# The first two weight units of a decoder trunk in two half passes over chunk 0, with three low parts made on GpSimd

### Which function is being tuned?

```python
h = layer_norm(x, ln_in_g, ln_in_b)                 # x: (1, 2048, 1024) f32
proj = h @ w_in                                     # 1024 x 2048: [pool v | gate B | gate C | conv in u]
pool_out = causal_multiscale_pool(v, pool_w, pool_scale)
conv_out = gated_short_conv(gb, gc, u, conv_w, conv_b)
mix = concat([pool_out, conv_out]) @ w_out
h = layer_norm(ALPHA * h + mix, ln1_g, ln1_b)
ffn = grouped_moe(h, w_router, router_bias, w1, w3, w2)   # 16 experts, top 2
out = layer_norm(ALPHA * h + ffn, ln2_g, ln2_b)
```

### Which lines change?

Units 0 and 1 multiply chunk 0 first by its rows 0 to 255 (`first_units`, h = 0), as soon as the low parts of tiles 0 and 1 are there, and then by rows 256 to 511; the transposes of tiles 2 and 3 stand between the sections of the first pass. Tile 1 is transposed into `acc[2:4]` instead of `tp`. The low parts of units 0, 1 and 2 are made on GpSimd, between and behind its inverse roots and ahead of its constant loads, and VectorE waits for them. ScalarE splits unit 0 before the first tile, unit 1 behind tile 1, and unit 2 behind tile 3.

```diff
@@ -283,6 +283,7 @@
         logits = ctx.enter_context(nc.psum_tensor("logits", [P, 512], F32))
 
 
+        first_banks = [tp, [a[:].rearrange("p (q t) -> p q t", t=P) for a in acc[2:4]], tp, tp]
         last_banks = [tp, [a[:].rearrange("p (q t) -> p q t", t=P) for a in acc[0:2]]]
 
 
@@ -464,30 +465,46 @@
             def unit_cols(slot, lo, n):
                 return [a[:, slot, lo:lo + n] for a in (ring_hi, ring_lo)]
 
-            def section(slot, which, bank):
+            def section(slot, which, bank, cols=slice(0, CHUNK)):
 
                 for k in range(KT):
                     w = unit_cols(slot, (2 * k + which) * P, P)
-                    mm = three(acc[bank][:], *w, ht_v[0][:, k, :], ht_v[1][:, k, :], k == 0, k == KT - 1)
+                    mm = three(acc[bank][:, cols], *w, ht_v[0][:, k, cols], ht_v[1][:, k, cols], k == 0, k == KT - 1)
                 return mm
 
-            def transpose_tile(rows, sem_out):
+            def first_units():
+
+                for h in range(2):
+                    pe.wait_ge(s_trlo, 4 * h + 4)
+                    for j in range(2):
+                        pe.wait_ge(s_lo, j + 1)
+                        for which in range(2):
+                            mm = section(j, which, 2 * j + which, slice(h * 2 * P, (h + 1) * 2 * P))
+                            if h == 1:
+                                mm.then_inc(s_sec[2 * j + which], 1)
+                            elif j == 0 and which == 1:
+                                tr_tile(0, 2)
+                            elif j == 1 and which == 0:
+                                tr_tile(0, 3)
+
+            def transpose_tile(rows, sem_out, banks=tp):
                 for b in range(2):
                     for q in range(4):
                         k = 4 * b + q
-                        mm = nc.tensor.transpose(tp[b][:, q, :], rows[:, k * P:(k + 1) * P], ident[:])
+                        mm = nc.tensor.transpose(banks[b][:, q, :], rows[:, k * P:(k + 1) * P], ident[:])
                     mm.then_inc(sem_out, 1)
 
             def tr_tile(c, t):
 
                 pe.wait_ge(s_h, c * TPC + t + 1)
 
-                if not (isinstance(c, int) and c == 0 and t == 0):
+                if not (isinstance(c, int) and c == 0 and t < 2):
                     pe.wait_ge(s_trlo, (c * TPC + t) * 2)
                 if t == 0 and not (isinstance(c, int) and c <= 1):
                     pe.wait_ge(s_h1tc, (c - 1) * TPC * 2)
 
-                transpose_tile(hres[:, t, :] if isinstance(c, int) and c == 0 else hrow[:, t % 2, :], s_tr)
+                transpose_tile(hres[:, t, :] if isinstance(c, int) and c == 0 else hrow[:, t % 2, :], s_tr,
+                               first_banks[t] if isinstance(c, int) and c == 0 else tp)
 
             def pool_map(c, g):
                 if isinstance(c, int) and c == 0 and g == 0:
@@ -517,7 +534,9 @@
             LAST = NCH - 1
 
             def chunk(c, first, last):
-                for j in range(8):
+                if first:
+                    first_units()
+                for j in range(2 if first else 0, 8):
                     g = j // 2
                     pe.wait_ge(s_lo, c * CU + j + 1)
                     if j == 0:
@@ -579,7 +598,7 @@
                         half(11, t, 1, 1)
 
             pe.wait_ge(s_cset, 1)
-            for t in range(TPC):
+            for t in range(2):
                 tr_tile(0, t)
             chunk(0, True, False)
             with pe.Fori(1, NCH - 1) as c:
@@ -729,7 +748,8 @@
             def tr_hi(c, t):
                 for b in range(2):
                     act.wait_ge(s_tr, (c * TPC + t) * 2 + b + 1)
-                    nc.scalar.copy(ht_v[0][:, 4 * b:4 * b + 4, t * P:(t + 1) * P], tp[b][:]).then_inc(s_trhi, 1)
+                    bank = first_banks[t] if isinstance(c, int) and c == 0 else tp
+                    nc.scalar.copy(ht_v[0][:, 4 * b:4 * b + 4, t * P:(t + 1) * P], bank[b][:]).then_inc(s_trhi, 1)
 
             def pool_mix_hi(c, g):
                 act.wait_ge(s_pm, c * NG + g + 1)
@@ -800,10 +820,12 @@
                     if 9 <= j and not last:
                         tr_hi(c + 1, j - 8)
 
-            for t in range(TPC):
-                tr_hi(0, t)
-                if t < 2:
-                    split_hi(t, 32, t)
+            split_hi(0, 32, 0)
+            tr_hi(0, 0)
+            tr_hi(0, 1)
+            split_hi(1, 32, 1)
+            tr_hi(0, 2)
+            tr_hi(0, 3)
             split_hi(0, 64, 2)
             act.wait_ge(s_const, 16 * N_CONST)
             nc.scalar.copy(pw_hi[:], pw_raw).then_inc(s_pw, 1)
@@ -934,6 +956,8 @@
                 norm_stats(rows)
                 if isinstance(c, int) and c == 0 and t == 0:
                     dve.wait_ge(s_gin, 32)
+                if isinstance(c, int) and c == 0 and t == 2:
+                    tr_lo(0, 1)
                 norm_rows(n, rows, g_in[:], b_in[:], s_h)
 
             def ln_h1(c, t, n):
@@ -946,7 +970,9 @@
                 for b in range(2):
                     dve.wait_ge(s_trhi, (c * TPC + t) * 2 + b + 1)
                     cols = (slice(None), slice(4 * b, 4 * b + 4), slice(t * P, (t + 1) * P))
-                    V.tensor_tensor(ht_v[1][cols], tp[b][:], ht_v[0][cols].bitcast(F32), ALU.subtract).then_inc(s_trlo, 1)
+                    bank = first_banks[t] if isinstance(c, int) and c == 0 else tp
+                    V.tensor_tensor(ht_v[1][cols], bank[b][:], ht_v[0][cols].bitcast(F32), ALU.subtract)\
+                        .then_inc(s_trlo, 1)
 
             def z_rows(c, g):
 
@@ -1081,14 +1107,12 @@
 
             ln_h(0, 0, 0)
             ln_h(0, 1, 1)
-            for t in range(TPC):
-                tr_lo(0, t)
-                if t < 2:
-                    ln_h(0, t + 2, t + 2)
-                if t == 0:
-                    split_lo(0, 1, 0)
-            for j in range(1, RING1 - 1):
-                split_lo(j % 2, j + 1, j)
+            tr_lo(0, 0)
+            ln_h(0, 2, 2)
+            ln_h(0, 3, 3)
+            tr_lo(0, 2)
+            tr_lo(0, 3)
+            dve.wait_ge(s_lo, 3)
             dve.wait_ge(s_pw, 1)
             V.tensor_tensor(pw_lo[:], pw_raw, pw_hi[:].bitcast(F32), ALU.subtract).then_inc(s_pw, 1)
             dve.wait_ge(s_cset, 2)
@@ -1369,8 +1393,18 @@
                     h_norm(c + 1, 2, n + 2)
                     h_norm(c + 1, 3, n + 3)
 
-            for t in range(TPC):
-                inv_root(t)
+            def split_lo(slot_in, count, slot):
+                pool.wait_ge(s_hi, count)
+                G.tensor_tensor(ring_lo[:, slot:slot + 1, :], staged(slot_in), ring_hi[:, slot:slot + 1, :].bitcast(F32),
+                                ALU.subtract).then_inc(s_lo, 1)
+
+            inv_root(0)
+            inv_root(1)
+            split_lo(0, 1, 0)
+            inv_root(2)
+            split_lo(1, 2, 1)
+            inv_root(3)
+            split_lo(0, 3, 2)
             with nc.allow_non_contiguous_dma(reason="small vectors by channel"):
                 pool.dma_start(cw[:], conv_w[0].rearrange("w (g p) -> p w g", p=P)).then_inc(s_const, 16)
                 pool.dma_start(cb[:], conv_b[0].rearrange("(g p) -> p g", p=P)).then_inc(s_const, 16)
```

### What does the profiler show before the change?

The page is one execution under the profiler, slowest core; times in us unless marked ns, Lnnn a source line. Parts: engine busy times, 40 slices in busy tenths (PEclk is TensorE's granted clock), DMA queues, the critical chain, the costliest instruction groups (busy, mean ns, idle before and its releaser), DMA issues. The chain is left out here.

```text
span 1495.7 us, 19094 instructions
## 1 busy us (share of the span) xinstructions
PE 1327.1 (89%) x6300; PEld 1110.0 (74%) x6301; DVE 828.2 (55%) x997; ACT 525.7 (35%) x583; POOL 299.8 (20%) x301
## 2 busy tenths in 40 slices
PE   2999999999999999805999999999999999999700
PEld 2888888888888888705888888888888888888600
DVE  6567585758575843694444552433533524535277
ACT  3323233323432341220344442433533424434222
POOL 3001010102010100450121121111211111111178
PEclk9999999999999999756999999999999999999955
DMA  7625445544453444250475775563665546763283
GB/s 196 179 86 167 141 127 183 183 127 140 168 182 99 142 162 174 106 203 26 154 224 153 225 219 154 164 212 89 224 200 165 168 146 171 222 211 95 56 315 140
DMA packets 145552, 243.02 MB, mean 162 GB/s; under 512 B 8464, under 2 KB 74016, under 8 KB 145520
## 3 DMA queue, kind: packets, MB, share of 16 engines
q1 hardware_dynamic: 123520, 171.98, 35.2%
q0 software_dynamic: 17968, 55.94, 14.3%
q10 hardware_dynamic: 4032, 14.68, 2.6%
HBM read 199.05 MB, written 52.43 MB: 168 GB/s over the span
## 5 line engine op out<-in xcount | busy, mean ns | idle before, releaser
L460 PE MATMUL acc<-ring_hi 128*128 128x512 f32 x768 | 302.3, 394 | 1.5 <-DVE ring_lo L949 1.5
L462 PE MATMUL acc<-ring_hi,ring_lo 128*128 128x512 f32 x768 | 299.9, 390 | 0.0
L461 PE MATMUL acc<-ring_lo,ring_hi 128*128 128x512 f32 x768 | 299.6, 390 | 0.0
L460 PE MATMUL acc<-ring_hi,xt_hi 128*128 128x512 f32 x640 | 253.7, 396 | 2.4 <-DVE xt_lo L1244 2.4
L462 PE MATMUL acc<-ring_hi,xt_lo 128*128 128x512 f32 x640 | 250.3, 391 | 0.0
L461 PE MATMUL acc<-ring_lo,xt_hi 128*128 128x512 f32 x640 | 250.1, 391 | 0.0
L1265 DVE TENSOR_TENSOR ring_lo<-stage_x,ring_hi 128x2048 fp32r<-128x2048 f32 x60 | 134.8, 2289 | 103.9 <-ACT ring_hi L707 103.6
L460 PEld LDWEIGHTS acc<-ring_hi 128*128 128x128 f32 x768 | 144.8, 188 | 31.1 <-issue 1.9
L462 PEld LDWEIGHTS acc<-ring_hi,ring_lo 128*128 128x128 f32 x768 | 144.6, 188 | 30.5
L461 PEld LDWEIGHTS acc<-ring_lo,ring_hi 128*128 128x128 f32 x768 | 144.9, 189 | 29.2
L1326 POOL TENSOR_TENSOR rstd<-vareps,half 128x1 f32<-128x1 f32 x32 | 47.8, 1494 | 463.8 <-DVE vareps L919 463.8
(11 more groups left out here) (213 smaller groups left out, 1619.6 us busy)
## 6 DMA issues: line engine op xcount, KB each, us to landing
stage_x<-in_exp_w SPq DMA_DIRECT2D x64, 1024.0 KB, 7.4
stage<-in_w_in SPq DMA_DIRECT2D x64, 512.0 KB, 5.4
stage<-in_exp_w SPq DMA_DIRECT2D x32, 1024.0 KB, 7.0
stage<-in_w_out SPq DMA_DIRECT2D x32, 512.0 KB, 5.0
h_scratch<-hres POOLq DMA_DIRECT2D x16, 512.0 KB, 3.0
sum_scratch<-hres ACTq DMA_DIRECT2D x16, 512.0 KB, 3.8
f_rows<-sum_scratch SPq DMA_DIRECT2D x16, 512.0 KB, 9.3
out<-f_rows SPq DMA_DIRECT2D x16, 512.0 KB, 2.6
```

Source lines behind the costliest of these rows:

```text
L460: nc.tensor.matmul(dst, w_hi, x_hi, start=start, stop=False)
L461: nc.tensor.matmul(dst, w_hi, x_lo, start=False, stop=False)
L462: return nc.tensor.matmul(dst, w_lo, x_hi, start=False, stop=stop)
```

### How long did it take before?

| what | value |
|---|---|
| time, median of 3 | 1493.08 us (1492.92 to 1497.52) |
| profiled execution, its time and its span | 1497.2 us, span 1495.7 us |
| busy share of PE, DVE, ACT, POOL | 89%, 55%, 35%, 20% |
| first weight matmul starts | 34.96 us |
| weight matmuls apart, until 38.94 us and after | about 0.43 us, then about 0.23 us |
| TensorE idle from 40 us to 200 us | none |

### What was expected?

The prediction took the kernel to be bound by TensorE, without a gap from the first weight matmul at 34.96 us. Its terms, minus 1 plus 2 us, summed to no change: 1493.5 us, range 1488 to 1498.5.

### What happened to the run time?

About level: a run takes 0.22% more time than it did.

The kernel after takes 1498.79 us (median of 19, 1496.61 to 1501.33), the one before in the same series 1495.03 us (median of 19, 1492.92 to 1498.86). The ratio is 1.0022, with a 95% interval of 1.0014 to 1.0030: slower by about 3.3 us by the ratio (the medians stand 3.8 us apart), a difference that is clear of the scatter and inside the 0.3% called "within".

What follows compares the result with a forecast made beforehand.

Steps and rivals of the forecast that it cites:

- Forecast of no change: Whole kernel: 1493.5 us, with the time within 0.3% of before; chance 0.69.
- The early start: Start-up: first weight matmul at 21 us, units 0 and 1 done near 48, some 10 us earlier.
- The rival by which the weight loads would hold them back: Units 0 and 1: 256 columns don't hide weight loads; third split 4 to 5 us later, 1499 us; slower over 0.3%: 0.14.
- The third split and the constants: GpSimd: split ends near 41.5 us, constants behind it land near 52 to 53, bank of c free near 58 to 59.
- the first term that was mis-sized: Start of unit 2 on TensorE, after waiting about 10 us for the bank of c: minus 1 us.
- the constants came 5 us sooner: Constant loads before unit 2: landing 5 us sooner than forecast keeps some of the 10 us; no separate chance given.
- The slow restart: TensorE after its wait for the bank: matmuls 0.43 us apart instead of 0.23 for 4 us, costing up to 2 us.
- the second term: Slow matmuls on TensorE after its wait for the bank: plus 2 us in the sum, put at up to 2.

### Why the prediction held: the mechanism was right, two terms were too small

**The cause.** The change starts the weight matmuls 14.2 us sooner (20.72 against 34.96 us) and ends units 0 and 1 almost 10 us sooner, and then loses all of it and 4.5 us more in one wait and the slow matmuls behind it. GpSimd issues the seven loads of constants behind its third split, so the issue starts at 41.97 us where it was 28.75; ScalarE can't go on to unit 3 before the last of them landed, at 54.91; VectorE's low part of unit 3 and `z_rows` hang on that, and only `z_rows` frees the bank that unit 2 needs. TensorE stands still for 11.5 us and starts unit 2 at 60.74 instead of 58.84. With the seven loads issued ahead of the third split, and nothing else changed, unit 2 started at 50.53 with no wait, and the kernel took 1485.69 us, 0.9938 of the one before (0.9913 to 0.9962). That shows it: the order of loads and split on GpSimd makes the difference between a loss of 0.2% and a gain of 0.6%.

**Forecast of no change.** It was forecast as within 0.3%, with a most likely time of 1493.5 us; measured was a ratio of 1.0022 (1.0014 to 1.0030). On the 1493.08 us that the forecast started from this is 1496.4 us, inside the range of 1488 to 1498.5; the median itself, 1498.79 us, is 0.3 us above it, in a longer series in which the kernel before has 1495.03. It is close to the edge: the 4.5 us by which chunk 0 is behind are 0.30% of the time. Of these 3.3 us show in the times, and the forecast had no term for what takes the rest back (last paragraph of this section). That the result stayed within 0.3% is in part luck.

**The early start.** The forecast put the first weight matmul at 21 us and the end of units 0 and 1 near 48; it was 20.72 and 49.2. Matmuls of 256 columns stood 0.12 us apart at the full clock, against 0.227 for 512 columns, so two halves cost 0.013 us more than a whole, 1.2 us over 96 of them. The rival by which the weight loads would hold them back and bring the third split 4 to 5 us later did not come, although the median is next to its 1499 us: the third split began at 37.41, and the forecast had it near 37.

**The third split and the constants.** The split was put at 37 to 41.5 us and ran from 37.41 to 42.0. The last load was forecast to land at 52 to 53 us and landed at 54.91; the bank was to be free at 58 to 59 and was free at 60.6. This is the first term that was mis-sized: minus 1 us forecast, plus 1.9 measured. Up to 1.4 us of it is a slip in the adding up: issue from 41.5, the last of the seven issues 5.0 us behind the first (28.75 to 33.73 before), and 6.9 us to its landing make 53.4, and with the forecast's own 5.8 us from there the bank is free at 59.2, a little behind the 58.84 at which unit 2 started before. The rest was measured: the issue began 0.5 us later (41.97), and the last load took 7.9 us (46.96 to 54.91) and not 6.9. Why it took 1 us longer was not tried; with the issue moved ahead it took 5.7 us (35.87 to 41.57). The forecast also said that some of the early start would be kept if the constants came 5 us sooner than it put them; with the issue moved ahead they came some 11 us sooner, and 8.3 us were kept.

**The slow restart.** It was put at up to 2 us, from matmuls 0.43 us apart instead of 0.23 for 4 us. The granted clock was 0.51 for 5.6 us. With 48 more matmuls into an unused bank during the wait, the granted clock stayed at 1.00, unit 2 still started at 60.46, and from there to ScalarE's copy of section u in group 3 it took 56.13 us, against 58.65 with the slow matmuls and 56.01 in the kernel before. That is the second term: 2.6 us and not up to 2, because the slow stretch was longer. Together 1.9 and 2.6 make the 4.5 us by which chunk 0 is behind.

**What was left out.** The forecast had nothing on GpSimd and VectorE getting in each other's way. VectorE's last pass of tile 2 took 5.52 us instead of 1.28, because it stood behind GpSimd's second split. With that split held back until the pass was over, unit 2 started 1.5 us sooner (59.26) and ScalarE's copy of section u came 1.43 us sooner. The split then fell on a pass of tile 3 (4.11 us instead of 1.27), and TensorE still waited 0.6 us for tile 3. So the effect is real and cost 1.4 us, by estimate 2.0 at most with that wait added, of the 4.5; the constants are the cause.

**Why the times differ by less than 4.5 us.** In the two profiled executions the clock of TensorE fell at different points of the routing behind the mixer, which was worth 4.9 us there, the other way. Over the series 3.3 us are left by the ratio and 3.8 by the medians. The time of one and the same kernel moves with the mean granted clock: of 14 executions of the kernel before in one series, the shortest (1493.21 us) had 0.951 and the longest (1499.03) 0.947. Where in the kernel the clock fell is known of the profiled executions alone, so that the routing is what makes up the difference is argued and not shown.

### What carries over to other kernels?

When work is moved to an idle engine, look at what that engine was about to issue next: a short instruction that somebody far away waits for (here seven loads, one semaphore) is delayed by the whole chain that the new work waits for, not only by the work. Put the issue of loads ahead of the work wherever nothing in the load needs it. And when an early start ends in a wait, the wait can cost the later end plus a restart at the low clock, as here, so a start that can't be kept up may be worse than a later one.

### What did the runs show of the hardware that was not expected?

- A pass of VectorE with two operands in SBUF stood still until the end of the GpSimd split under which it started, which reads SBUF too. GpSimd's split ran from 22.04 to 26.61 us; the pass that started at 22.18 ended at 27.70, 1.09 us behind the split's end, and took 5.52 us against 1.28 alone. In the run that held that split back, it ran from 23.57 to 28.18; the pass of tile 3 that started at 25.16 took 4.11 us and ended 1.09 us behind it again. VectorE's subtractions with one operand in PSUM were not touched: two took 1.29 us together under the first split (15.68 to 20.57). The Trainium skill says this in "SBUF — State Buffer", section "Who interferes with whom": a VectorE instruction with two SBUF inputs contends with a GpSimd one that reads SBUF, and one with at most one SBUF input doesn't, outside the modes that use two ports. It calls the pair of ports that the two engines share an exclusive lock, and says that the order of issue decides who blocks. The rows here agree, with 5.52 us against 1.28.
- After the 11.5 us of idle time TensorE's granted clock was 0.51 for 5.6 us and 1.00 from there, which is the lower of its two levels (1.2 and 2.4 GHz) and then the upper. In the run with the constants first, a wait of 2.1 us for tile 3 was already followed by a granted clock of 0.50 (34 to 36 us), and a wait of 1.4 us in the kernel after was not.
- The granted clock of the profile reads 1.00 for the first weight matmuls of the kernel before (35 to 39 us), which stood 0.43 us apart, and 1.00 for those behind, at 0.23. So at the beginning of this program the spacing tells the level, and the row doesn't.
- Where the clock falls in a stretch of thin work was not the same in the five profiled executions. From ScalarE's first copy of the last `h1` rows to the router's exponential it took 16.1 us before, 11.2 after, 13.6 with the constants first, 15.4 with TensorE kept busy and 11.1 with the second split held back, on the same instructions. Each is one execution of another kernel, so how much of this comes from the kernel and how much from the execution is not shown.
